# Memory's keys and values computed in plain fp32 inside the first block, kept in DRAM, and norms with a late root

## The diff under test

Four things change.

1. The stage that normed and projected the memory (`xa_kv`) is gone from both layers of the second block, and so is the load of the memory at the start of that block.
2. In layer l of the first block the attention stage now loads the memory and the key half of wkv of layer l through the ring, ahead of its own loads, norms and transposes the memory, and computes the keys with plain fp32 matmuls (one pass of the program, weights not split) into banks 6 and 7, ahead of the attention scores. The recurrent stage computes the values in the same way, two matmuls of 128x512 after every second group of its own matmuls, for which its rotation of banks is cut from four to three pairs. Keys and values are stored to a DRAM buffer and loaded back during the query projection of the second block. In layer 1 the fold of gate rows (8 matmuls, and its taking on VectorE) moves from behind the top-k to ahead of it.
3. The norms ahead of the query projection and of the FFN in the second block become "late": x itself is transposed, scaled by the norm's gain alone, and 1/rms is applied later, in the softmax's scale and in the FFN's silu and product.
4. Some semaphores are merged (`la_...`), with the same order.

```diff
@@
     k = st['k']
     if st['early'] == 'ffn':
         early_splits(c, act, st)
-    if not st['beside']:
+    if not st['beside'] and not st['late']:
         norm_squares_act(c, act, st)
 
-    if st['x_before']:
+    if st['x_before'] and not st['late']:
         act.wait_ge(c.s['x_ready'], NT * st['x_before'])
     if st['last_tile'] is not None:
         act.wait_ge(c.s['proj_done'], 2 * st['last_tile'] + 2)
@@
             o = act.activation(r32(c.hT[:, kc, :]), c.pb[j][:, i * S:i * S + S],
                                ACT.Identity if st['shift'] else ACT.Copy, bias=shift, scale=scale)
         o.then_inc(c.s['h_hi'], 1)
+    if st['late']:
+        norm_squares_act(c, act, st)
 
 
 def norm_pool(c, pool, st):
@@
     for n in range(NT):
         pool.wait_ge(c.s['norm_ss'], NT * k + n + 1)
         c.pstep(pool.tensor_scalar(c.ms[:, n:n + 1], c.ss[:, n:n + 1], 1.0 / D, EPS, ALU.mult, ALU.add))
-        pool.tensor_tensor(c.rstd[:, n:n + 1], c.ms[:, n:n + 1], c.neghalf[:, 0:1], ALU.pow)\
-            .then_inc(c.s['norm_rstd'], 1)
+        ins = pool.tensor_tensor(c.rstd[:, n:n + 1], c.ms[:, n:n + 1], c.neghalf[:, 0:1], ALU.pow)
+        if st['qscale']:
+            c.pstep(ins)
+            ins = pool.tensor_scalar(c.qscale[:, n:n + 1], c.rstd[:, n:n + 1], st['qscale'], None, ALU.mult)
+        ins.then_inc(c.s['norm_rstd'], 1)
 
 
 def norm_scale_dve(c, dve, st):
@@
 
 def norm_dve(c, dve, st):
     k = st['k']
-    if st['mod'] != 1 and not st['beside']:
+    if st['mod'] != 1 and not st['beside'] and not st['late']:
         norm_scale_dve(c, dve, st)
     if not st['early']:
         first_split(c, dve, st['next'], 0)
@@
         o.then_inc(c.s['h_lo'], 1)
 
 
+def norm_turn_late_pe(c, pe, st):
+
+    for j in range(4):
+        for sem in ('proj_evac_a', 'proj_evac_b'):
+            pe.wait_ge(c.s[sem], st['last_tile'] + j // 2)
+        for i in range(2):
+            kc = 2 * j + i
+            for n in range(NT):
+                mm = pe.transpose(c.pb[j][:, i * S + n * P:i * S + n * P + P],
+                                  st['src'][:, n, kc * P:kc * P + P], c.ident[:, :])
+        mm.then_inc(c.s['norm_turned'], 1)
+
+
 def norm_turn_pe(c, pe, st):
     k = st['k']
     for n in range(NT):
-        pe.wait_ge(c.s['norm_xn'], NT * k + n + 1)
+        pe.wait_ge(c.s['norm_xn'], st['xn'] + n + 1)
         for j in range(4):
             for i in range(2):
                 kc = 2 * j + i
@@
 
 
 def norm_pe(c, pe, st):
-    if not st['beside']:
+    if st['late']:
+        norm_turn_late_pe(c, pe, st)
+    elif not st['beside']:
         norm_turn_pe(c, pe, st)
     if st['mod'] == 1:
         ada_fold_cols_pe(c, pe, 0, 0, c.pb[4][:, 0:16])
@@
 def ffn_act(c, act, st):
     k, steps = st['k'], st['steps']
     base = 2 * steps * k
+    if st['late']:
+        act.wait_ge(c.s['norm_rstd'], st['late'])
 
     def hi(q, r, m):
         ffn_hi(c, act, st, q, r, m)
 
     def silu(n, m):
         act.wait_ge(c.s['ffn_gu'], m * 2 + (base + n + 1))
-        act.activation(c.fs[:, n, :], c.pb[4 + n][:, 0:FT], ACT.Silu).then_inc(c.s[f'ffn_silu{n}'], 1)
+        scale = c.rstd[:, n:n + 1] if st['late'] else 1.0
+        act.activation(c.fs[:, n, :], c.pb[4 + n][:, 0:FT], ACT.Silu, scale=scale).then_inc(c.s[f'ffn_silu{n}'], 1)
 
     def copyT(n, m):
         act.wait_ge(c.s[f'ffn_turned{n}'], m + (steps * k + 1))
@@
 
 def ffn_dve(c, dve, st):
     k, steps = st['k'], st['steps']
+    if st['late']:
+        dve.wait_ge(c.s['norm_rstd'], st['late'])
 
     def lo(q, r, m):
         ffn_lo(c, dve, st, q, r, m)
 
     def mult(n, m):
         dve.wait_ge(c.s[f'ffn_silu{n}'], m + (steps * k + 1))
-        dve.tensor_tensor(c.fa[:, n, :], c.fs[:, n, :], c.pb[4 + n][:, FT:2 * FT], ALU.mult)\
-           .then_inc(c.s[f'ffn_act{n}'], 1)
+        if st['late']:
+            ins = dve.scalar_tensor_tensor(c.fa[:, n, :], c.pb[4 + n][:, FT:2 * FT], c.rstd[:, n:n + 1], c.fs[:, n, :],
+                                           ALU.mult, ALU.mult)
+        else:
+            ins = dve.tensor_tensor(c.fa[:, n, :], c.fs[:, n, :], c.pb[4 + n][:, FT:2 * FT], ALU.mult)
+        ins.then_inc(c.s[f'ffn_act{n}'], 1)
 
     def lowT(n, m):
         dve.wait_ge(c.s[f'ffn_T_hi{n}'], m + (steps * k + 1))
@@
                 mask = a['mask'](n).unsqueeze(1).broadcast_to([P, m, s])
                 c.vstep(dve.tensor_tensor(L[:, i:i + m, :], src, mask, ALU.add))
         c.vstep(dve.tensor_reduce(c.mx[:, 0:H], L, AX, ALU.max))
-        dve.tensor_scalar(c.nmx[:, n, 0:H], c.mx[:, 0:H], -a['scale'], None, ALU.mult)\
-           .then_inc(c.s['att_max'], 1)
+        if a.get('late'):
+            dve.wait_ge(c.s['norm_rstd'], a['late'])
+            ins = dve.tensor_scalar(c.nmx[:, n, 0:H], c.mx[:, 0:H], c.rstd[:, n:n + 1], -a['scale'], ALU.mult, ALU.mult)
+        else:
+            ins = dve.tensor_scalar(c.nmx[:, n, 0:H], c.mx[:, 0:H], -a['scale'], None, ALU.mult)
+        ins.then_inc(c.s['att_max'], 1)
 
     def probabilities(n):
         call, s = a['calls'][n], a['keys'](n)
@@
         call = a['calls'][n]
         L = att_view(a, n)
         act.wait_ge(c.s['att_max'], call['a'] + 1)
+        scale = c.qscale[:, n:n + 1] if a.get('late') else a['scale']
         for i in range(H):
             row = L[:, i, :]
-            act.activation(row, row, ACT.Exp, bias=c.nmx[:, n, i:i + 1], scale=a['scale'],
+            act.activation(row, row, ACT.Exp, bias=c.nmx[:, n, i:i + 1], scale=scale,
                            accum_out=c.esum[:, n, i:i + 1]).then_inc(c.s['att_exp'], 1)
     for n in range(NT):
         call = a['calls'][n]
@@
                             [(c.z[:, ch, Z_AV:Z_AV + HD], ch * A_HEADS + 3 * g, 3) for ch in range(n + 1)])
                            for g in range(2)],
              out=(0, 3), ready=[('dsa_rel', 2 * k + 2)])
-    st = dict(kind='dsa', k=k, evacuated=evacuated, att=attend_plan(core, a))
+    st = dict(kind='dsa', k=k, evacuated=evacuated, att=attend_plan(core, a), kv=kv_jobs(core, k), gates=[])
     if k == 0:
-        st['own'] = [ada_job(core, 0, 2, i) for i in range(KD)]
+        st['gates'] = [ada_job(core, 0, 2, i) for i in range(KD)]
+    st['own'] = [st['kv'][0]] + [x[0] for x in st['kv'][1]] + st['gates']
 
     def fill(c, dve, n):
         if k == 0:
@@
     return st
 
 
+MEM_KV = 4
+KV_ACT = 13
+KV_STORED = 160
+
+
+def kv_jobs(core, l):
+
+    view = rows_view(core.t['xattn_wkv_2'][l])
+    mem = core.t['mem_2'][0]
+    first = job(core, [(n * D, 1, D, mem[n * P:n * P + P, :].unsqueeze(1)) for n in range(NT)],
+                ('kv_pe', 8 * l + 4))
+    keys = gemm_jobs(core, view, 0, 512, KD, ('kv_pe', 8 * l + 6), lambda: ('kv_pe', 8 * l + 5))
+    return first, keys
+
+
+def kv_value_jobs(core, l):
+    view = rows_view(core.t['xattn_wkv_2'][l])
+    return gemm_jobs(core, view, 512, 512, KD, ('kv_pe', 8 * l + 8), lambda: ('kv_pe', 8 * l + 7))
+
+
+def kv_memT(c, kc):
+
+    return (c.hT if kc < 4 else c.hL)[:, 3 + kc % 4, :]
+
+
+def kv_squares_act(c, act, l, j):
+    wait_job(c, act, j)
+    mem = c.ring[:, j % RING, :].rearrange('p (n d) -> p n d', n=NT)
+    scratch = c.hT[:, 3:7, :].rearrange('p m t -> p (m t)')
+    for n in range(NT):
+        act.activation(scratch, mem[:, n, :], ACT.Square, accum_out=c.kvss[:, n:n + 1]).then_inc(c.s['kv_act'], 1)
+        act.wait_ge(c.s['kv_act'], KV_ACT * l + n + 1)
+
+
+def kv_scale_act(c, act, l, j):
+    mem = c.ring[:, j % RING, :].rearrange('p (n d) -> p n d', n=NT)
+    act.wait_ge(c.s['kv_rstd'], l + 1)
+    for n in range(NT):
+        act.activation(mem[:, n, :], mem[:, n, :], ACT.Copy, scale=c.kvrstd[:, n:n + 1]).then_inc(c.s['kv_act'], 1)
+
+
+def kv_rstd_pool(c, pool, l):
+    pool.wait_ge(c.s['kv_act'], KV_ACT * l + 2)
+    c.pstep(pool.tensor_scalar(c.kvms[:, :], c.kvss[:, :], 1.0 / D, EPS, ALU.mult, ALU.add))
+    pool.tensor_tensor(c.kvrstd[:, :], c.kvms[:, :], c.neghalf[:, 0:NT], ALU.pow).then_inc(c.s['kv_rstd'], 1)
+
+
+def kv_turn_pe(c, pe, l, j):
+    mem = c.ring[:, j % RING, :].rearrange('p (n d) -> p n d', n=NT)
+    pe.wait_ge(c.s['kv_act'], KV_ACT * l + 4)
+    for b in range(MEM_KV):
+        if b >= 2:
+            pe.wait_ge(c.s['kv_act'], KV_ACT * l + 4 + b - 1)
+        for i in range(2):
+            kc = 2 * b + i
+            for n in range(NT):
+                mm = pe.transpose(c.pb[6 + b % 2][:, i * S + n * P:i * S + n * P + P], mem[:, n, kc * P:kc * P + P],
+                                  c.ident[:, :])
+        mm.then_inc(c.s['kv_pe'], 1)
+
+
+def kv_take_act(c, act, l):
+    at = COL1['mem_norm_g_2'] + KD * l
+    for b in range(MEM_KV):
+        act.wait_ge(c.s['kv_pe'], 8 * l + b + 1)
+        for i in range(2):
+            kc = 2 * b + i
+            ins = act.activation(kv_memT(c, kc), c.pb[6 + b % 2][:, i * S:i * S + S], ACT.Copy,
+                                 scale=c.col1[:, at + kc:at + kc + 1])
+        ins.then_inc(c.s['kv_act'], 1)
+
+
+def kv_keys_pe(c, pe, l, jobs):
+
```

(160 more changed lines are left out.)

## The program it belongs to

```python
def rmsnorm(x, g):
    xf = x.astype(jnp.float32)
    y = xf * lax.rsqrt(jnp.mean(xf * xf, axis=-1, keepdims=True) + EPS)
    return (y * g.astype(jnp.float32)).astype(x.dtype)
...
def first_block(x, ...):
    for l in range(DEPTH):
        mod = cond @ w_ada[l] + b_ada[l]
        sh1, sc1, g1, sh2, sc2, g2 = [m[:, None, :] for m in jnp.split(mod, 6, axis=-1)]
        h = rms_norm(x, g_norm_mix[l]) * (1 + sc1) + sh1
        z = h @ w_in[l]
        ...
        a_out = dsa_mixer(...)      # index scores, top 64 of 256 keys, softmax attention, 6 heads
        b_out = hgrn2_mixer(...)    # gated recurrence, 6 heads
        c_out = gmlp_mixer(...)
        mix = jnp.concatenate([a_out, b_out, c_out], axis=-1) @ w_out[l]
        x = x + g1 * mix
        ...                         # dense FFN or mixture of experts
    return rms_norm(x, g_final)
...
def memory_cross_attention(h, mem_n, wq, wkv, wo):
    q = (h @ wq).reshape(B, S, XA_HEADS, XA_HEAD_DIM)
    k, v = jnp.split(mem_n @ wkv, 2, axis=-1)           # wkv: 1024 x 1024
    ...
    s = jnp.einsum('bshd,bmhd->bhsm', q, k).astype(jnp.float32) * (XA_HEAD_DIM ** -0.5)
    p = jax.nn.softmax(s, axis=-1).astype(v.dtype)
    return jnp.einsum('bhsm,bmhd->bshd', p, v).reshape(B, S, XA_WIDTH) @ wo
...
def second_block(x, mem, ...):
    for layer in range(DEPTH):
        x = x + mix                                     # even_mixer or odd_mixer of rmsnorm(x)
        mem_n = rmsnorm(mem, mem_norm_g[layer])
        x = x + memory_cross_attention(rmsnorm(x, norm_xattn_g[layer]), mem_n,
                                       xattn_wq[layer], xattn_wkv[layer], xattn_wo[layer])
        x = x + swiglu_2(rmsnorm(x, norm_ffn_g[layer]), ffn_w_gate_up[layer], ffn_w_down[layer])
    return rmsnorm(x, final_norm_g)
```

## Baseline

| | before |
|---|---|
| time, median of 3 | 2552.24 us (2548.92 to 2554.69) |
| profiled execution | 2553.62 us, span 2551.9 us |
| mean granted TensorE clock | 0.937 of full speed |
| TensorE busy | 2248.3 us (88%) |
| VectorE busy | 1848.8 us (72%) |
| ScalarE busy | 1327.1 us (52%) |
| DMA | 595.23 MB, mean 233 GB/s |

### One profiled run, no edit

One profiled execution on the slowest core, in us unless ns is written; L12 is line 12 of the kernel. 1 busy time (PEld: TensorE's weight loads), 2 busy tenths in 40 slices (PEclk: granted clock), 3 DMA queues, 4 the chain that ended last, 5 costly groups with the idle time before them and its releaser, 6 DMA issues. The chain is left out here.

```text
span 2551.9 us, 29954 instructions
## 1 busy us (share of the span) xinstructions
PE 2248.3 (88%) x11133; PEld 1882.6 (74%) x11133; DVE 1848.8 (72%) x1853; ACT 1327.1 (52%) x1334; POOL 55.0 (2%) x130
## 2 busy tenths in 40 slices
PE   3946899794689999999999999987879999787998
PEld 3826788673578888888888888867767879676786
DVE  6887667678589888888888888866655446655454
ACT  2423343352267777777777777754444435343343
POOL 2000000000000000000000000000000000000000
PEclk9956999897799999999999999997989999898999
DMA  8840578560169999999999999984424554331553
GB/s 299 284 155 4 205 289 290 215 208 2 33 245 355 360 351 352 364 350 350 363 361 345 356 363 358 363 304 137 148 83 148 197 185 142 99 121 62 180 173 133
DMA packets 298170, 595.23 MB, mean 233 GB/s; under 512 B 20315, under 2 KB 98374, under 8 KB 298054
## 3 DMA queue, kind: packets, MB, share of 16 engines
q1 hardware_dynamic: 292352, 586.55, 65.0%
q10 hardware_dynamic: 5702, 7.04, 0.8%
HBM read 592.47 MB, written 1.05 MB: 233 GB/s over the span
## 5 line engine op out<-in xcount | busy, mean ns | idle before, releaser
L136 PE MATMUL bank<-ring_rounded,hT_rounded 128*128 128x512 f32 (+3 forms) x944 | 372.8, 395 | 19.4 <-DVE ring_rounded L291 5.5
L136 PE MATMUL bank<-ring_rounded,z_rounded 128*128 128x512 f32 x896 | 355.6, 397 | 0.3 <-DVE ats_rounded L2837 0.3
L136 PE MATMUL bank<-ring_rounded,L_rounded 128*128 128x512 f32 x712 | 283.3, 398 | 18.6 <-DVE ats_rounded L826 12.1
L2833 DVE TENSOR_TENSOR ring_rounded<-ring,zT_rounded 128x2048 fp32r<-128x2048 f32 x112 | 256.0, 2291 | 49.8 <-ACT zT_rounded L2746 49.2
L138 PE MATMUL bank<-zT_rounded,L_rounded 128*128 128x512 f32 x712 | 278.9, 392 | 0.0
L137 PE MATMUL bank<-zT_rounded,ats_rounded 128*128 128x512 f32 x712 | 278.7, 391 | 0.0
L2833 DVE TENSOR_TENSOR ring_rounded<-ring,z_rounded 128x2048 fp32r<-128x2048 f32 x112 | 254.2, 2289 | 19.5 <-ACT z_rounded L2746 18.5
L2746 ACT ACTIVATE z_rounded<-ring 128x2048 fp32r<-128x2048 f32 x112 | 213.2, 1919 | 54.4 <-DMA ring<-in_moe_w_up 34.1
L2746 ACT ACTIVATE zT_rounded<-ring 128x2048 fp32r<-128x2048 f32 x112 | 214.5, 1915 | 27.5 <-DMA ring<-in_moe_w_down 26.2
L136 PEld LDWEIGHTS bank<-ring_rounded,hT_rounded 128*128 128x128 f32 x944 | 181.0, 192 | 55.8 <-issue 13.6
L136 PEld LDWEIGHTS bank<-ring_rounded,z_rounded 128*128 128x128 f32 x896 | 168.3, 188 | 37.7 <-DVE ats_rounded L2837 1.0
(11 more groups left out here) (493 smaller groups left out, 5027.0 us busy)
## 6 DMA issues: line engine op xcount, KB each, us to landing
ring<-in_moe_w_gate SPq DMA_DIRECT2D x224, 512.0 KB, 4.8
...
```

Of the source, the lines that this page charges most:

```text
L136: pe.matmul(out, r32(a[0]), r32(b[1]), start=start, stop=False, skip_group_check=True)
L2833: dve.tensor_tensor(r32(w), w, high(c.hi_moe[slot]), ALU.subtract).then_inc(E[kind + '_lo'], 1)
```

## Forecast, written ahead of the run

In the second block the removed stage was taken to hold up TensorE for 29.6 us ahead of the query projection. Gains of 55 and 7 us against a price of 20: 2552 - 62 + 20 = 2510 us, range 2494 to 2534.

## Timing with the edit

The kernel now needs 2.3% less time.

The changed kernel takes 2490.16 us (median of 4, 2485.17 to 2496.19) against 2552.58 us (2548.92 to 2554.69): ratio 0.9766, 95% interval 0.9746 to 0.9786, so 62 us less.

What follows compares the result with a forecast made beforehand.

Steps and rivals of the forecast that it cites:

- The price in the first block: First block, keys in the top-k and values in the recurrent stage: 8 us on layer 0 and 12 on layer 1, 20 in all.
- The tail of the recurrent stage: Recurrent stage: two more matmuls per level nearly fill TensorE, and its tail and the shorter rotation add some, not sized separately.
- the size of the work: First block: 840 ns per fp32 matmul of 128x512, so keys and values cost 13.4 us each in each layer.
- The stage of the second block: Second block, both layers: removing the stage ahead of the query projection gains 2 x 27.5 = 55 us.
- late root: Second block, start of each FFN: squares, root and scaling taken out, about 3.5 us a layer, 7 in all.
- The gate weights: First block: three ring slots ahead of the gate weights, which hold VectorE up by a few microseconds.
- Layer 1: First block, layer 1: a price of 12 us, with the moved fold, 8 matmuls or 6.7 us, ahead of the top-k.

## Looking back

### Why the forecast was wrong

The mechanism was right, and one term of the sum was mis-sized; that others came out near was in part luck. The forecast took 62 us off for the second block and added 20 us for the first. Measured in the two traces, from the first bank of the second block's first projection to the end the kernel gained 64.9 us; that stretch took 729.1 to 733.6 us in the five traces that have the same code there, so the 3 us above the forecast say nothing. Up to that bank the kernel lost nothing (0.2 us gained), and the two stages that took in the keys and values, attention and recurrence, grew by only 4.2 us in both layers together.

- **The price in the first block (forecast: 20 us; this is the step that failed).** The forecast let the keys be mostly hidden, saw TensorE nearly full in the recurrent stage and ended at 8 us for layer 0 and 12 for layer 1. The matmuls keep TensorE busy for about 62 us (keys 14.2 us a layer, values 17.4 and 16.4). What was wrong is how much of this shows. With three quarters of them left out the kernel took 2486.17 us against 2490.16 (the intervals overlap), and its two stages were 5.9 us shorter. Against the kernel before, the two stages together grew by 4.2 us (204.9 to 209.2). That the second block's first bank comes no later even so has other causes. The changed kernel's trace is 1.4 us ahead before the stages begin. The stretch from layer 1's stage to the end of the mixture of experts, which neither the change nor a run touches, was 2.2 us shorter, and took 1059.6 to 1063.3 us in the seven traces; both are taken for the spread of single executions. And 1.4 us are gained between the final norm and that bank, where the memory is no longer loaded: 26.2 us before, 24.8 now, and 23.7 to 23.9 in the five other runs without this load.

- **Why it shows so little: VectorE sets the pace of both stages, and TensorE's clock rises with the added work.** In the top-k the kernel before had TensorE waiting 21 us for VectorE in one piece; the keys end at 157.2 us, and the scores behind them start at 159.55, in time for VectorE, which comes at 160.89 (160.98 before) and waits 0.25 us for the second half. In the recurrent stage the forecast added two matmuls per level to TensorE's 15.5 busy us of 20. But those 15.5 us were measured at a granted clock of 0.63, between the levels of 1.2 GHz (0.5) and 2.4 GHz (1.0). With the values in the gaps the clock was 0.95, a level's own records took 1.93 us instead of 3.52, and with the value step's 1.98 us TensorE needs 3.9 us for a level for which VectorE needs 4.1. The Trainium skill, "TensorE: Matmul & The Clock Gate", section "What's actually happening", says that "the default state is throttled, and activity releases the throttle"; the trace agrees, with 0.63 against 0.95 for the same stage. The other traces show the same link: from 200 to 220 us the clock was 0.90, 0.95 and 1.00 in the three kernels with all values once, and 0.63, 0.66 and 0.69 in the kernel before and in the two runs with two of eight value steps. In layer 1 it was 0.78 before (622 to 645 us) and 1.00 with the values (629 to 656). In the run with two of eight k-steps a value step at a granted clock of 0.51 took 3.78 us beside a level of 4.13: 7.9 us against VectorE's 4.1. Had all steps run so, 3.8 us in each of 16 levels would have shown, an estimate of 61 us from those two records, and hardly anything of the gain would have been left; no run has this case.

- **Where the 4.2 us lie.** From its first matmul to VectorE's first reduction behind it the recurrent stage took 42.9 and 40.1 us before and takes 41.0 and 38.3 now: with the values in it, it is 3.7 us shorter in the two layers. The price stands ahead of it, 2.2 us in layer 0 and 5.7 in layer 1, where the rows on layer 1 below show it.

- **The tail of the recurrent stage.** The forecast added something for the last value step ahead of the output matmuls. It does delay them by 2.0 us (33.8 us after the stage's first matmul before, 35.8 now), but they then run at a granted clock of 1.00 instead of 0.50, 4.1 us instead of 7.9. With only two of the eight value steps kept, both far from the tail, the output matmuls took 5.9 and 6.7 us and the stages were as long as with all of the work in them; with two kept of which one stands just ahead of the output matmuls, these took 4.2 us. That step about pays for itself.

- **What came out near by luck: the size of the work.** The forecast took 840 ns for a fp32 matmul of 128x512 and so 13.4 us each for keys and values. That is the mean of one record, and such a matmul leaves two: a value step of two matmuls has four records, and the fold of the gate rows, which the forecast and the description of the change count as 8 matmuls or 6.7 us, is four matmuls (one for each of four banks) with eight. TensorE's timeline of the kernel before, the fold in layer 0:

```profile
187.02 5.40 PE L929 MATMUL bank<-ada,ones 128*128 128x512 f32 x8 [3.17 <-DVE hL_rounded L1246]
```

  That is 1.35 us a matmul at a granted clock of 0.68, and 21.6 us each for keys and values at that price. The measured 14.2 and 17.4 us come near 13.4 only because the clock was higher: at 1.00 a matmul of a value step took 0.99 us, at 0.51 it took 1.89.

- **The stage of the second block (forecast: 27.5 us a layer, and 7 us for the late root of the two FFN norms).** The sum came out, the split did not. On TensorE the memory's projection stood ahead of the query projection (busy 26.2 of the 31 us from 1826 to 1857 us), and with the stage gone the first exponential of the cross-attention came 26.9 us earlier in layer 0 and 62.6 us in layer 1. With the norms computed in the old way and all else changed, the kernel took 2506.33 us, 16 us more by the medians, 12 by the ratios and 19 in the second block of its trace. So the late root carries 12 to 19 us, not 7, and without it the second block gains some 46 us, not 55: the late root also serves the two query projections, where squares, root and scaling (5.4 and 6.5 us) would otherwise stand in the open, since the stage that hid them is gone.

- **The gate weights.** The forecast had three ring slots ahead of them holding VectorE up in layer 0 by a few microseconds. VectorE took them at 132.00 us without a wait (132.25 before): they did not. It began the index scores 1.2 us later, counted from the stage's start, because the fold of columns ahead of them on TensorE took 6.00 us against 4.83.

- **Layer 1.** The forecast put 12 us there, with the fold of the gate rows ahead of the top-k. The stage grew by 3.9 us. VectorE's timeline of the kernel before in layer 1: index scores, additions of the fold, logits.

```profile
571.59 0.29 DVE L1412 TENSOR_SCALAR ats<-L,iw 128x128 f32<-128x128 f32 x1 [1.60 <-ACT L L1504]
...
594.23 2.47 DVE L952 TENSOR_TENSOR grow<-grow,bank 128x512 f32<-128x512 f32 x4
599.10 1.15 DVE L1216 TENSOR_TENSOR xn<-bank,sel 128x384 f32<-128x384 f32 x2 [2.40 <-PE bank L1171]
```

  The same of the changed kernel.

```profile
574.36 0.28 DVE L1574 TENSOR_SCALAR ats<-L,iw 128x128 f32<-128x128 f32 x1 [4.89 <-ACT L L1676]
...
583.29 2.48 DVE L981 TENSOR_TENSOR grow<-grow,bank 128x512 f32<-128x512 f32 x4 [3.79 <-PE bank L958]
...
604.61 1.15 DVE L1245 TENSOR_TENSOR xn<-bank,sel 128x384 f32<-128x384 f32 x2 [0.92 <-PE bank L1200]
```

The loss ahead of the top-k is 9.5 us: 3.3 us more waiting for ScalarE, which norms the memory first, and 6.3 us for the fold (3.79 us of waiting and 2.48 us of additions). Behind the top-k the additions and the wait for the scores, 4.9 us together, shrink to 0.9. The output matmuls give back 3.8 us as in layer 0, and the value step ahead of them costs some 2. With the fold put back behind the top-k, and all else as changed, the stage was 2.4 us longer.

- **How near the edge it is.** With every added matmul issued twice the kernel took 2542.47 us, 52 us more, with VectorE waiting 11.9 and 14.7 us for the scores. The room that the forecast doubted is there once, and not twice.

What stays open: the sum of medians is not finer than a few microseconds, so the 6 us of the matmuls and the 4.2 us of the stages rest on single traces, in which layer 0's stage with the same code took from 112.8 to 115.3 us; whether the clock alone, with other work in place of the values, gives the same tail was not tried.
